# Eight-core hybrid decoder trunk: six attention tiles split into two fp32r halves, weighted values in four batches, a reordered opening and end, and seven weight chunks landing in the room of x

**Profile.** The page is one execution under the profiler, slowest core; times in us unless marked ns, Lnnn a source line. Parts: engine busy times, 40 slices in busy tenths (PEclk is TensorE's granted clock), DMA queues, the critical chain, the costliest instruction groups (busy, mean ns, idle before and its releaser), DMA issues.

```text
span 280.1 us, 3919 instructions; the slowest of 8 cores (274.5 to 280.1 us)
## 1 busy us (share of the span) xinstructions
PE 268.7 (96%) x1472; PEld 219.5 (78%) x1472; DVE 177.6 (63%) x242; ACT 169.0 (60%) x238; POOL 24.8 (9%) x42
## 2 busy tenths in 40 slices
PE   7799999999999999999999999999999999999991
PEld 2578888779999999999879656678888888877750
DVE  3367612537843116448964456998999788778883
ACT  3376576854302055155536676679989778678862
POOL 5000000002011013131232310000000000000000
PEclk9979999999999999999999999999999999999998
DMA  5999999639902000001380599999999999999701
GB/s 159 264 322 307 317 264 281 219 115 260 357 20 75 2 0 0 2 0 56 107 289 3 171 262 305 349 335 319 304 318 345 316 318 305 343 338 334 286 10 75
DMA packets 17075, 59.19 MB, mean 211 GB/s; under 512 B 2320, under 2 KB 2448, under 8 KB 17056
## 3 DMA queue, kind: packets, MB, share of 16 engines
q1 hardware_dynamic: 17056, 58.94, 66.2%
HBM read 58.41 MB, written 0.52 MB: 210 GB/s over the span
## 4 chain that ended last, share of the span: by engine, by line
PE 73%; DMA 18%; DVE 4%; ACT 3%; issue 1%; ACTq 0%; DVEq 0%
PE psum L1137 19%; PE psum L1035 14%; DMA raw<-w_all 14%; PE psum L1285 10%; PE psum L1308 5%; PE psum L1122 5%; PE psum L1231 3%; PE psum L1182 3%; PE psum L1214 3%; DMA x_raw<-xt 2%; DVE rc_lo L751 2%; PE psum L1168 2%; PE psum L1199 2%; PE psum L1083 2%; PE psum L1164 2%; DMA head<-head 1%
## 5 line engine op out<-in xcount | busy, mean ns | idle before, releaser
L751 DVE TENSOR_TENSOR rc_lo<-raw,rc_hi 128x1024 fp32r<-128x1024 f32 x49 | 57.8, 1221 | 13.5 <-ACT rc_hi L557 13.3
L557 ACT ACTIVATE rc_hi<-raw 128x1024 fp32r<-128x1024 f32 x49 | 49.8, 1052 | 8.0 <-DMA raw<-w_all 7.9
L1137 PE MATMUL psum<-xt_hl,rb_hi 128*128 128x320 f32 (+2 forms) x224 | 51.3, 317 | 0.2 <-DVE k_tail L833 0.2
L751 DVE TENSOR_TENSOR rb_lo<-raw,rb_hi 128x1024 fp32r<-128x1024 f32 x33 | 39.7, 1222 | 14.5 <-ACT rb_hi L557 14.0
L557 ACT ACTIVATE rb_hi<-raw 128x1024 fp32r<-128x1024 f32 x33 | 34.2, 1055 | 12.1 <-PE psum L1137 7.5
L1137 PEld LDWEIGHTS psum<-xt_hl,rb_hi 128*128 128x128 f32 x224 | 37.9, 188 | 0.6 <-issue 0.4
L1035 PE MATMUL psum<-wv_hi,xt_hl 128*128 128x512 f32 x112 | 36.4, 406 | 1.8 <-DVE xt_hl L768 1.8
L1137 PE MATMUL psum<-xt_hl,rb_lo 128*128 128x320 f32 (+2 forms) x112 | 35.3, 315 | 0.0
L1035 PEld LDWEIGHTS psum<-wv_hi,xt_hl 128*128 128x128 f32 x112 | 21.8, 194 | 7.2 <-issue 2.2
L661 ACT ACTIVATE a_buf<-psum 128x384 f32<-128x384 f32 (+5 forms) x14 | 7.1, 504 | 27.9 <-PE psum L1199 23.4
L1035 PE MATMUL psum<-wv_lo,xt_hl 128*128 128x512 f32 x56 | 22.5, 401 | 0.0
(11 more groups left out here) (194 smaller groups left out, 480.3 us busy)
## 6 DMA issues: line engine op xcount, KB each, us to landing
raw<-w_all SPq DMA_DIRECT2D x91, 512.0 KB, 15.7
row<-x_rows SPq DMA_DIRECT2D x9, 512.0 KB, 6.3
x_raw<-xt SPq DMA_DIRECT2D x7, 520.0 KB, 11.0
x_tok<-x_rows SPq DMA_DIRECT2D x1, 512.0 KB, 5.3
g_final_b<-g_final SPq DMA_DIRECT2D x1, 512.0 KB, 15.1
out<-o_buf SPq DMA_DIRECT2D x2, 256.0 KB, 2.2
head<-head SPq DMA_DIRECT2D x1, 396.0 KB, 3.8
x_raw<-xt SPq DMA_DIRECT2D x1, 256.0 KB, 4.8
```

Source lines behind the costliest of these rows:

```text
L557: nc.scalar.activation(parts(n)[0], raw[raw_slot(n)][:], ACT.Copy).then_inc(hi_done, 1)
L751: nc.vector.tensor_tensor(lo, raw[raw_slot(n)][:], hi.bitcast(F32), ALU.subtract).then_inc(lo_done, 1)
L1137: ins = nc.tensor.matmul(dst, w, x, start=(k == 0 and i == 0), stop=(k == KT - 1 and i == len(passes) - 1))
```

**Old kernel.**

| what | value |
|---|---|
| time, median of 3 runs (range) | 278.89 us (277.42 to 279.39) |
| profiled execution, own time | 281.91 us |
| its span on the slowest core (core 3) | 280.1 us |
| spans of the 8 cores | 274.5 to 280.1 us; all but cores 1 and 3 under 276 |
| busy on core 3: TensorE, VectorE, ScalarE, GpSimd | 268.7 (96%), 177.6 (63%), 169.0 (60%), 24.8 us (9%) |
| granted TensorE clock on core 3, whole span; 14 to 28 us; all 14 us stretches from 28 to 266 us | 0.989; 0.88; 1.00 |
| share of DMA busy, 14 to 42 us; 84 to 126 us; 168 to 252 us | 0.99 to 1.00; 0.00 to 0.11; 0.99 to 1.02 |
| share of the chain that ended last: PE, DMA, DVE, ACT | 73%, 18%, 4%, 3% |

**Reference program.**

```python
h = concat([meta_tokens, x])                      # 16 + 1024 tokens, D = 1024
u = rms_norm(h, g_mix) @ w_in                     # conv, pool, q, k, v columns in one projection
y_conv = c_b * causal_dwconv(c_c * c_x, w_conv)
y_pool = multiscale_pool(p_in, w_pool, pool_scale)
# stick-breaking attention, 8 heads of 64
z = (q @ k.T) * scale
log_keep = where(mask, log_sigmoid(-z), 0)        # = -softplus(z)
between = cumsum(log_keep, reverse=True) - log_keep
a = where(mask, exp(log_sigmoid(z) + between), 0)
y_attn = a @ v
h = h + concat([y_conv, y_pool, y_attn]) @ w_out
h = h + square(relu(rms_norm(h, g_mlp) @ w_up)) @ w_down      # D_FF = 4096
out = rms_norm(h, g_final)[:, N_META:]
```

**Change tried.**

- The suffix sums of tiles 8 to 13 take softplus as two fp32r halves too (VectorE makes them); tile 7 stays whole.
- `weigh` is called in four batches (tiles 0 to 2, 3 to 6, 7 to 9, 10 to 13) instead of after each tile, with five homes for the weights instead of two. Projection steps and the output projection are dealt anew over the slots; its part 3 comes after the last `weigh`.
- The first seven chunks of the deep ring land in the lo half of their own ring pair (in the room of x) once the key projections have ended, so they take no landing slot.
- The loads of the opening wait for one another, the second part of x comes in two pieces, and the first pass over the values goes through key blocks 0 to 3 first. Rows of x are loaded and squared in between.
- The last group of the MLP is summed in column cuts of 512, 256 and 256, the output is stored in three pieces, one of them issued by ScalarE.
- Regions of SBUF start at other offsets, and the value weights get a longer step.

```diff
+LAST_CUTS = [(0, 512), (512, 256), (768, 256)]
+LAST_BANKS = (5, 6, 1)
+OUT_CUTS = [(0, 352), (352, 288), (640, 384)]
+LINE = 256
+WV_STEP = ATTN + LP % (LINE // 4)
...
+    cursor[0] += (LINE // 2 - cursor[0]) % LINE
     XT = region(2 * KT * LP * 4)
...
+    cursor[0] += (LINE // 2 - cursor[0]) % LINE
     RING = region(3 * 2 * CW * 4)
...
-    wv_hi = at("wv_hi", [P, KT, ATTN], F32R, AR)
-    wv_lo = at("wv_lo", [P, KT, ATTN], F32R, AR + KT * ATTN * 4)
+    wv_hi_rows = at("wv_hi", [P, KT, WV_STEP], F32R, AR + N_META * 4)
+    wv_lo_rows = at("wv_lo", [P, KT, WV_STEP], F32R, AR + N_META * 4 + KT * WV_STEP * 4)
+    wv_hi, wv_lo = wv_hi_rows[:, :, 0:ATTN], wv_lo_rows[:, :, 0:ATTN]
...
-    a_buf = at("a_buf", [P, 2, BANK], F32, o + 16384)
+    a_buf = [at(f"a_buf{i}", [P, BANK], F32, i) for i in (o + 16384, o + 18432, KR + 2 * KHALF - BANK * 4, o + 24576, o + 26624)]
...
+    raw += [at(f"raw{15 + i}", [P, CW], F32, XT + i * HI_LO + HI_LO // 2) for i in range(RING_C)]
...
-    RAW_AT = DEEP_AT + 1
+    RAW_AT = DEEP_AT + RING_C
     RAW_RING = (11, 12, 13, 14, 0, 1, 2, 3)
-    RAW_DEEP = (4, 5, 6, 11, 12, 13, 14, 0, 1, 2, 7, 8, 9, 10, 3)
+    RAW_DEEP = (4, 5, 6, 0, 1, 2, 3, 11, 12, 13, 14, 7, 8, 9, 10)
+    IN_PLACE = 15
...
+        if DEEP_AT <= n < RAW_AT:
+            return IN_PLACE + n - DEEP_AT
...
-    X_PARTS = [(0, 0, HEAD_X), (0, HEAD_X, 256), (0, HEAD_X + 256, LP - HEAD_X - 256)] + [(k, 0, LP) for k in range(1, KT)]
+    X_PARTS = [(0, 0, HEAD_X), (0, HEAD_X, 256), (0, HEAD_X + 256, LP - HEAD_X - 256)] + [(1, 0, LP - BANK), (1, LP - BANK, BANK)]
+    X_PARTS += [(k, 0, LP) for k in range(2, KT)]
...
-    WHOLE_FROM = NT
+    WHOLE_TILES = range(NT, 8)
+
+    def split(t):
+        return t not in WHOLE_TILES
...
+    A_HOME = (0, 1, 2, 0, 1, 2, 3, 4, 0, 1, 3, 4, 0, 1)
+    WEIGH_AT = {3: (0, 1, 2), NT: (3, 4, 5, 6), 10: (7, 8, 9), SLOTS: (10, 11, 12, 13)}
...
-    SHARES = {-1: 12, 0: 12, 1: 12, 2: 12, 3: 8, 4: 8, 5: 8, 6: 8, 7: 8, 8: 8}
-    OUT_SLOTS = {0: 10, 1: 11, 2: 12, 3: 13}
+    SHARES = {-1: 12, 0: 12, 1: 12, 2: 12, 3: 8, 4: 8, 5: 6, 6: 6, 7: 6, 8: 6, 9: 8}
+    OUT_SLOTS = {0: 11, 1: 12, 2: 13}
...
+                elif raw_slot(n) >= IN_PLACE:
+                    sp_eng.wait_ge(proj_ready, UNIT_CONV)
...
             load_x(FIRST)
-            for j in range(1, V_CHUNKS):
-                load_chunk(j)
-                load_x(FIRST + 2 * j - 1)
-                load_x(FIRST + 2 * j)
+            load_x(FIRST + 1)
+            sp_eng.wait_ge(x_loaded[FIRST - 1], 16)
+            load_chunk(1)
+            sp_eng.wait_ge(x_loaded[FIRST], 16)
+            load_x(part_of(2))
+            sp_eng.wait_ge(raw_loaded[1], 16)
+            load_x(part_of(3))
+            sp_eng.wait_ge(x_loaded[part_of(2)], 16)
+            load_chunk(2)
+            load_x(part_of(4))
+            sp_eng.wait_ge(x_loaded[part_of(3)], 16)
+            for i in range(ROW_RING):
+                load_row(i)
+                if i == 1:
+                    load_chunk(3)
+                if i < 3:
+                    load_x(part_of(5 + i))
+            load_row(ROW_RING)
...
             for k in range(KT):
+                if k >= 5:
+                    square(k - 5)
...
-            for i, (x, w, x_done, w_done) in enumerate(((0, wv_hi, x_hi_done, wv_first_made), (0, wv_lo, x_hi_done, wv_lo_done),
-                                                        (1, wv_hi, x_lo_done, wv_first_made))):
-                pe.wait_ge(w_done, 1)
-                for b in range(NB):
+            for blocks in (range(NB // 2), range(NB // 2, NB)):
+                for i, (x, w, x_done, w_done) in enumerate(((0, wv_hi, x_hi_done, wv_first_made), (0, wv_lo, x_hi_done, wv_lo_done),
+                                                            (1, wv_hi, x_lo_done, wv_first_made))):
+                    pe.wait_ge(w_done, 1)
+                    for b in blocks:
...
                 suffix_sums(s)
-                if s >= 1:
-                    weigh(s - 1)
+                for t in WEIGH_AT.get(s, ()):
+                    weigh(t)
...
-            weigh(SLOTS - 1)
+            for t in WEIGH_AT[SLOTS]:
+                weigh(t)
+            for n in range(2):
+                mix_out(3, n)
...
+            def finish(part):
+                c0, w = LAST_CUTS[part]
+                for j in range(4):
+                    n = chunk_of("down", FG - 1, j)
+                    wait_chunk(n)
+                    hi, lo = parts(n)
+                    for i, (m, x) in enumerate(((mt_hi, hi), (mt_hi, lo), (mt_lo, hi))):
+                        ins = nc.tensor.matmul(psum[:, LAST_BANKS[part], 0:w], m[:, (FG - 1) % 2, j * P:(j + 1) * P], x[:, c0:c0 + w],
+                                               start=(part == 2 and j == 0 and i == 0), stop=(j == 3 and i == 2), skip_group_check=True)
+                ins.then_inc(sum_ready, 1)
```

More of the change, by code:

```diff
@@ L235, in parts @@
     def parts(n):
-        if n < V_CHUNKS:
-            return tuple(w[:, 2 * n:2 * n + 2, :].rearrange("p k n -> p (k n)") for w in (wv_hi, wv_lo))
         hi, lo = ring_b[n % RING_B] if n < DEEP_AT else ring_deep[(n - DEEP_AT) % RING_DEEP]
@@ L247, in trunk, with part_of @@
     UNIT_CONV = UNITS.index(("cc", 0))
-    X_PARTS = [(0, 0, HEAD_X), (0, HEAD_X, 256), (0, HEAD_X + 256, LP - HEAD_X - 256)] + [(k, 0, LP) for k in range(1, KT)]
+    X_PARTS = [(0, 0, HEAD_X), (0, HEAD_X, 256), (0, HEAD_X + 256, LP - HEAD_X - 256)] + [(1, 0, LP - BANK), (1, LP - BANK, BANK)]
+    X_PARTS += [(k, 0, LP) for k in range(2, KT)]
     FIRST = sum(k == 0 for k, _, _ in X_PARTS)
     WARM_STEPS = 10
+    ROWS_AFTER = {Q_AT: (5, 6), Q_AT + 1: (7, 8), Q_AT + 2: (9,)}
+    def part_of(k, c=LP):
+        return next(n for n, (kk, c0, w) in enumerate(X_PARTS) if kk == k and c <= c0 + w)
     def value_raw(k):
@@ L265, in trunk, with splits_to @@
     SLOTS = 2 * NT
-    WHOLE_FROM = NT
+    WHOLE_TILES = range(NT, 8)
+    def split(t):
+        return t not in WHOLE_TILES
+    def splits_to(t):
+        return sum(split(i) for i in range(t + 1))
     def first(b):
@@ L291, in piece, with home_free @@
         return view[0:rows(b), o:o + width(b)]
+    A_HOME = (0, 1, 2, 0, 1, 2, 3, 4, 0, 1, 3, 4, 0, 1)
+    WEIGH_AT = {3: (0, 1, 2), NT: (3, 4, 5, 6), 10: (7, 8, 9), SLOTS: (10, 11, 12, 13)}
+    def home_free(t):
+        return max((i for i in range(t) if A_HOME[i] == A_HOME[t]), default=-1) + 1
     def both(view, t, b):
@@ L390, in trunk @@
             sem("gained"), sem("stored"))
-        o_made = [sem("o_made0"), sem("o_made1")]
+        o_made = [sem("o_made0"), sem("o_made1"), sem("o_made2")]
         def used(n):
@@ L449, in _ @@
                 sp_eng.dma_start(pool_w[r:r + HD, g // 2, r:r + HD], w_pool[g]).then_inc(map_loaded, 16)
-            for i in range(ROW_RING):
-                load_row(i)
             for n in range(Q_AT, CHUNKS):
                 load_chunk(n)
[L454 to L457, removed]
+                for i in ROWS_AFTER.get(n, ()):
+                    load_row(i)
+                if n == RAW_AT + 10:
                     sp_eng.wait_ge(proj_free, len(UNITS))
@@ L462, in _ @@
                     sp_eng.dma_start(g_final_b[:], g_final.partition_broadcast(P)).then_inc(g_final_loaded, 16)
-            for n in range(2):
+            for n, (c0, w) in enumerate(OUT_CUTS[:2]):
                 sp_eng.wait_ge(o_made[n], 1)
-                sp_eng.dma_start(out[:, n * BANK:(n + 1) * BANK], o_buf[:, n * BANK:(n + 1) * BANK]).then_inc(stored, 16)
-            sp_eng.wait_ge(stored, 32)
+                sp_eng.dma_start(out[:, c0:c0 + w], o_buf[:, c0:c0 + w]).then_inc(stored, 16)
+            sp_eng.wait_ge(stored, 16 * len(OUT_CUTS))
         @block.gpsimd
@@ L552, in split_hi @@
                     act.wait_ge(*used(n - RING_DEEP))
-                elif n >= DEEP_AT:
-                    act.wait_ge(proj_ready, len(UNITS))
-                elif n >= Q_AT + RING_B:
+                elif Q_AT + RING_B <= n < DEEP_AT:
                     act.wait_ge(*used(ring_turn(n)))
@@ L577, in _ @@
                     nc.scalar.activation(xt_hl[:, 0, k, c0:c0 + w], x_part(i), ACT.Copy, scale=x_gain(k)).then_inc(x_hi_done, 1)
-            for i in range(ROW_RING):
+            for i in (ROW_RING - 1, ROW_RING):
                 square(i)
             split_hi(4)
-            for i in range(ROW_RING, ROWS):
+            for i in range(ROW_RING + 1, ROWS):
                 square(i)
@@ L642, in soft @@
                 b = t - Z_RING
-                if b >= WHOLE_FROM:
+                if b >= 0 and split(b):
+                    act.wait_ge(sp_split, splits_to(b))
+                elif b >= 0:
                     act.wait_ge(s_ready, b + 1)
-                elif b >= 0:
-                    act.wait_ge(sp_split, b + 1)
                 if b >= 0:
@@ L656, in weights @@
                 act.wait_ge(s_ready, t + 1)
-                if t >= 2:
-                    act.wait_ge(a_used, t - 1)
```

(85 more changed lines are left out.)

2 lines of the change are left out of this document (1 added, 1 removed).

**Predicted.** TensorE, 96% busy and 73% of the chain of waits, was taken to bound the kernel almost throughout. The terms summed to 9.6 us, from 278.9 to about 269.3; predicted 269.0 us, range 264.0 to 274.0.

**After the run.** Slower: a run takes 4.8% more time than it did.

The change made the kernel slower: 292.15 us (291.26 to 293.41) against 279.07 us (277.42 to 279.39), a ratio of 1.0477 with a 95% interval of 1.04 to 1.0555. The forecast was 269.0 us, 264 to 274. In some executions two of the eight cores kept a clock near 1 and ended at 277 to 281 us; the others, and so the time, were the same in all.

The account below looks back on a forecast made before the run.

Parts of the forecast that it names:

- the opening: Start of the kernel: closing TensorE's 1.82 us wait for x and the lower clock behind it returns 3 of 3.5 us.
- The rival named in the forecast: Chained loads come late, TensorE stops 2 us at three steps, clock falls each time: about 283 us; slower by over 1%: 0.05.
- Suffix sums: Last tiles: splitting softplus of six tiles saves about 1.9 us on TensorE; VectorE has room for the added copies.
- Seven chunks in the room of x: MLP: chunks loaded while the DMA stood idle return 1.5 of 2.4 us of waits for chunks.
- Batches: Projection matmuls right after a weighing run slower (1.18 against 1.00 us); ten such breaks fewer give about 1.8 us.
- later part of the output projection: Output projection: its later part covers the last features, perhaps 0.4 us.
- End: Kernel end: sum, square and scaling of 0.7 us each act on shorter cuts, worth about 1 us.

**Why the prediction was wrong.**

**Main cause.** The step that failed is the opening. The forecast read a gap of TensorE of 1.82 us and a lower clock behind it as a loss, and counted 3 us for closing it. The gap did close: the second step over the values began at 11.69 us instead of 14.11. But on all eight cores of the profiled execution the granted clock then fell to 0.81 at 10 to 13 us and stayed there for about 160 us; the same 132 key projections took 23.89 us instead of 21.30. With the old opening put back and everything else of the change in place, the clock was 0.987 or more on all cores and the time 276.58 instead of 292.15 us, so the new opening cost 15.6 us of a change that otherwise saved 2.6. With the old homes put back instead, measured beside it, the low clock stayed on 30 of 32 core records. Which part of the opening brings it is less sure: with one line changed, so that TensorE's first passes run over all eight key blocks again, the clock was 0.979 or more and the time 283.01 us, but on another chip, where the changed kernel was not repeated.

**The gap was also priced too high.** The 1.82 us and the lower clock are those of the slowest core of an execution that took 281.91 us, 3 us more than the median from which the forecast subtracts. On the other seven cores of that execution the wait for the second part of x was 0 to 1.3 us, and the clock did not fall behind it. So the clock's part was there on one core of eight, and the wait was smaller on the others.

**The rival named in the forecast** had the loads come late and the clock fall at each stop of TensorE. It was the reverse: the second step began earlier, TensorE hardly stopped, and the clock fell all the same, to another level. That rival had the direction, not the cause.

**A second loss of the opening**, not forecast either: the last rows of x are now spread behind the first three chunks of the queries, no longer all behind the first, and the last of their squares ends at about 52 us instead of 43, so the scale of the values is ready late. With the clock near full, in the run with the first passes over all eight key blocks, TensorE waited 3.7 to 5.9 us at about 51 us for ScalarE to save the values, and on most cores went on at half clock. On the slowest core it waited 4.5 us and then took 6.36 us for 16 matmuls that take 3.69 with the old opening:

```profile
55.90 6.36 PE psum L1121 x16
```

```profile
53.04 3.69 PE psum L1107 x16
```

At their end it was 5.5 us behind the run with the old opening (62.26 against 56.73 us). That is most of the 6.4 us between 283.01 and 276.58.

**Suffix sums.** The term was right for TensorE and wrong for the kernel. The forecast gave six tiles 1.9 us from splitting their softplus. The last tile's sums did shrink, from 0.96 to 0.64 us. "VectorE has room for the added copies" was read from its share of the whole kernel, 63%. In the last tiles it had none: between 150 and 165 us it was busy 14.26 of 15 us, also with mixed features and weight chunks, and TensorE waited 3.1 us in three places on every core. With the old opening and those six tiles whole again the waits were 0.2 us and the time 274.45 against 276.58 us; the stretch from the first key projection to the first up projection was 1.4 us shorter on six cores and 3.0 on two. The 1.9 us of the forecast came out as a loss of that size.

**Seven chunks in the room of x.** The forecast found 2.4 us of waits for chunks in the MLP (its own numbers sum to 271.65 us, not 271.9, which makes 2.6) and took 1.5. With the old opening and whole tiles every core took 92.4 or 92.5 us from the first up projection to the last sum. Before, the slowest core took 95.3, so 2.9 us came back there, but the middle of the eight cores took 93.2. And the moved homes alone in the kernel before gave 91.9 to 92.9 us, and 278.03 against 279.21 us. So the size fits on the slowest core, but it isn't shown that the chunks gave it.

**Batches.** Forecast 1.8 us, and 0.4 for the later part of the output projection. With the old opening and the last tiles whole, the stretch from the first key projection to the first up projection was 110.7 to 110.8 us on all eight cores, and 113.8 to 113.9 both before and with the moved homes alone. So batches, new dealing and later output projection gave 3.0 us together, more than the 2.2 forecast; the split of the last tiles took half or all of it back.

**End.** From the begin of the last sum to the end of the span it was 5.7 to 6.1 us on the eight cores before and 5.3 to 5.9 after, some 0.3 us for the forecast 1 (0.6 on the slowest core).

**What stays open.** Why the clock falls in one opening and not in the other is not shown. It is not the gaps of the single core: with the first passes over all key blocks a core that had no gap in its opening kept 1.00, in the changed kernel a core that waited 0.6 us fell, and in a run with the old homes four cores kept 1.00 through an opening nearly without gaps and fell at about 66 us, after a wait that all four had had at once. Nor is it dense work on all cores as such, which goes on at 1.00 through the whole MLP. That many cores start dense work together fits the falls, but in the run with the first passes over all key blocks seven of the eight cores also came back to the full clock within 5 us of each other, at 57 to 61 us, and did not fall; it was not tried by itself. What sets the length of some 160 us is open too.

**What to carry to other kernels.**

On eight cores, read the granted clock of every core after closing a gap: here an opening that let the second step begin 2.4 us earlier on the slowest core cost 15.6 us, because the clock stayed at 0.81 for some 160 us. Price a gap on all cores and against the median execution, not on the slowest core of a slower one. Read the room of a helper engine from the stretch where its work is added, not from its share of the whole. And when loads are reordered so that one consumer starts sooner, look for the consumer that now starts later.

**What the runs showed of the hardware that was not expected.**

A granted clock of 0.81, which lasted 159 to 163 us on each of the 20 cores that show it in a trace. It began at 10 to 13 us or at 65 to 66 us, soon after the clock had come to full, and it ended without a wait: on all 20 TensorE was busy throughout the last 3 us before, in one run in the middle of the MLP. A mean clock of 0.88 to 0.90, as such a stretch gives, stands on 40 of 48 core records of the changed kernel, 30 of 32 with the old homes, 24 of 32 with two added waits of TensorE in the opening, and on none of 32 with the first passes over all key blocks, none of 32 with the old opening; of the kernel before, 6 of 160 have a mean of 0.82 to 0.91, without a trace. It came by pairs of cores (0 and 1, 2 and 3, and so on). The Trainium skill, page "TensorE: Matmul & The Clock Gate", Part 1, lets the limit take the whole die and hold while the load lasts. The level agrees, but here cores 0 and 1 could keep 0.98 beside 2 and 3 at 0.89, with two added waits just two cores of each die fell, and the limit was gone in the MLP, under a load as dense as before.

At 0.81 the matmuls of the key projections were only 1.12 times as long (23.89 to 21.30 us for 132), not 1/0.81 = 1.23 times. Those are 84 of 320 columns and 48 of 400, so 0.46 ns a column at 1.00 and 0.52 at 0.81. Why the loss is smaller than the clock's was not tried.
